# A one-core decoder step: larger rows in the weight loads, matmul transposes in the sample rounds, and bookkeeping moved on the vector engine

**Profiler page.** The page is one execution under the profiler, slowest core; times in us unless marked ns, Lnnn a source line. Parts: engine busy times, 40 slices in busy tenths (PEclk is TensorE's granted clock), DMA queues, the critical chain, the costliest instruction groups (busy, mean ns, idle before and its releaser), DMA issues. The chain is left out here.

```text
span 1641.9 us, 21752 instructions
## 1 busy us (share of the span) xinstructions
PE 1487.1 (91%) x8310; PEld 698.9 (43%) x8310; DVE 706.8 (43%) x1676; ACT 340.9 (21%) x607; POOL 87.5 (5%) x126
## 2 busy tenths in 40 slices
PE   3999999877777978799999999999999999999996
PEld 3568777655555744233333333333333333333332
DVE  2263333366666354544343342342342342442443
ACT  3014121156454111111111111111111111111110
POOL 2200000222200110000000000000000000000001
PEclk9998899977677997899999999999999999999999
DMA  9773832433311384899999999999999999999994
GB/s 334 255 288 110 337 109 83 154 128 129 127 42 64 122 290 152 322 410 409 410 410 410 410 409 410 409 410 409 410 410 409 410 409 410 409 410 409 410 410 165
DMA packets 145171, 501.84 MB, mean 306 GB/s; under 512 B 6352, under 2 KB 12292, under 8 KB 144855
## 3 DMA queue, kind: packets, MB, share of 16 engines
q1 hardware_dynamic: 134832, 463.07, 72.2%
q0 software_dynamic: 10288, 38.08, 6.6%
HBM read 495.56 MB, written 9.15 MB: 307 GB/s over the span
## 5 line engine op out<-in xcount | busy, mean ns | idle before, releaser
L1086 PE MATMUL bank_v<-arena 128*64 128x512 f32 (+16 forms) x5232 | 870.7, 470 | 91.3 <-DVE arena L1580 22.0
L1086 PEld LDWEIGHTS bank_v<-arena 128*64 128x64 f32 (+7 forms) x5232 | 377.0, 144 | 546.8 <-issue 414.7
L1086 PE MATMUL bank_s<-arena 128*64 128x512 f32 (+3 forms) x1936 | 479.6, 560 | 0.8 <-DVE arena L834 0.8
L1086 PEld LDWEIGHTS bank_s<-arena 128*64 128x64 f32 (+3 forms) x1936 | 184.8, 151 | 248.7 <-issue 220.3
L899 DVE TENSOR_SCALAR arena<-bank_v 128x512 f32<-128x512 f32 x32 | 22.1, 692 | 422.8 <-PE bank_v L1086 422.6
L913 DVE TENSOR_TENSOR arena<-bank_v,arena 128x512 f32<-128x512 f32 (+1 forms) x192 | 123.4, 682 | 148.9 <-PE bank_v L1086 148.9
L1090 PE MATMUL bank_s<-const_tables,arena 32*128 32x32 f32 (+3 forms) x683 | 111.4, 293 | 17.4 <-DVE arena L906 8.6
L918 DVE TENSOR_TENSOR x_rows<-x_rows,arena 128x512 f32<-128x512 f32 (+1 forms) x192 | 123.8, 684 | 3.3
L1090 PEld LDWEIGHTS bank_s<-const_tables,arena 32*128 32x128 f32 (+3 forms) x683 | 79.4, 146 | 88.3 <-DVE arena L906 40.3
L985 ACT ACTIVATE arena<-arena 128x512 f32<-128x512 f32 x32 | 20.2, 631 | 458.6 <-DVE arena L899 458.6
L2085 ACT ACTIVATE arena<-bank_s 64x256 f32<-64x256 f32 (+8 forms) x152 | 79.6, 523 | 103.4 <-PE bank_s L1090 95.4
(11 more groups left out here) (106 smaller groups left out, 568.5 us busy)
## 6 DMA issues: line engine op xcount, KB each, us to landing
arena<-in_w_gu SPq DMA_DIRECT2D x128, 2048.0 KB, 18.2
arena<-in_w_dn SPq DMA_DIRECT2D x64, 2048.0 KB, 18.7
arena<-in_w_ada SPq DMA_DIRECT2D x12, 2048.0 KB, 10.8
arena<-in_w_in SPq DMA_DIRECT2D x10, 2048.0 KB, 15.3
arena<-in_state_win_kv POOLq DMA_DIRECT2D x8, 512.0 KB, 6.8
arena<-in_w_out SPq DMA_DIRECT2D x2, 2048.0 KB, 21.2
out_win_sample<-in_state_win_kv POOLq DMA_DIRECT2D x1, 4064.0 KB, 27.4
x_rows<-in_x_prompt POOLq DMA_DIRECT2D x4, 512.0 KB, 8.9
```

The costliest lines, as they stand in the source:

```text
L1086: return pe.matmul(out, l, r, start=first, stop=last)
```

**Timings so far.**

| What | us |
|---|---|
| median of 3 runs | 1636.12 |
| lowest, highest | 1635.35, 1638.73 |
| the profiled execution | 1643.8 |
| its span, first to last instruction | 1641.9 |
| PE busy in the span | 1487.1 (91%) |
| DVE, ACT, POOL busy | 706.8, 340.9, 87.5 |

**Task.**

```python
mod = silu(c) @ w_ada + b_ada                  # 9 rows x 6 parts of 1024 columns
h = rmsnorm(x) * (1 + scale1) + shift1         # parts 0 and 1
z = h @ w_in + b_in                            # two token mixers from one projection
# A: mLSTM matrix memory, 4 heads; B: sparse attention, 8 heads, 2 key groups
#    for the samples: compressed, selected and window keys out of a paged cache
x = x + gate1 * (sigmoid(ga) * up_m + sigmoid(gb) * up_a) @ w_out
h2 = rmsnorm(x) * (1 + scale2) + shift2
x = x + gate2 * top4_of_32_experts(h2)         # w_gu: 32 x 1024 x 2048, w_dn: 32 x 1024 x 1024
```

**Change tried.** It has nine edits.

1. A chunk of `w_ada` is 512 rows by 1024 columns; a part takes two chunks, accumulated in one bank (`ada_part`). The order of the parts between the projections changes with it.
2. POOL counts itself into the barrier before the rounds early (`left_early`) and only later waits for the others (`joined`).
3. In `turn(r)` of the rounds, transposes become plain matmuls with the identity, 64 columns wide, placed so that the two rows of a pair land on the two halves of the partitions. Each engine then copies a group in two copies of 128 partitions, reading with a step of 8 words and writing runs.
4. In `norm(r)` ACT adds eps itself and reads the bank; two one-element activations ahead of it and behind it bring the tables.
5. The split of the expert biases moves out of the merging to the residuals.
6. The bookkeeping of the overflow blocks moves behind the first five expert blocks, which DVE has written out.
7. `w_gu` is loaded in four chunks of 256 rows by 2048 columns, and a partition takes neighbouring rows, so that its run is 4096 fp32 in `w_gu` and in `w_dn`. PE frees a chunk of `w_gu` after each quarter.
8. To fit that, the expert inputs are transposed with columns taken 2 or 4 apart (`turn(bank, rows, per)`).
9. In the tail DVE adds three of the six pieces.

```diff
-STAGE1 = [("row", 1), ("row", 2), ("row", 3), ("ada", 8), ("ada", 9), ("row", 0), ("ada", 10), ("col", 0), ("ada", 11),
-          ("col", 1), ("ada", 4), ("ada", 5), ("ada", 6), ("ada", 7)]
+STAGE1 = [("row", 1), ("row", 2), ("row", 3), ("ada", 4), ("row", 0), ("col", 0), ("ada", 5), ("col", 1), ("ada", 2), ("ada", 3)]
...
+        def left_early(eng, who):
+            barriers[who] = barriers.get(who, 0) + 1
+            eng.nop().then_inc(sem("stage_left"), 1)
+        def joined(eng, who):
+            eng.wait_ge(sem("stage_left"), 5 * barriers[who])
...
-                return kt_(A["w_ada"][0][:, n * 512:(n + 1) * 512])
+                rows = slice(tag[2] * 512, tag[2] * 512 + 512)
+                return kt_(A["w_ada"][0][rows, n * D:(n + 1) * D])
...
+            def ada_part(part):
+                b = fill(pe, "v", ("ada", part))
+                n = 32 if part < 2 else 9
+                for half in range(2):
+                    w = weights(pe, ("ada", part, half))
+                    for t in range(4):
+                        for j in range(4):
+                            last = mm(b[32 * j:32 * j + n, 0:256], csil[:, 4 * half + t, 0:n], w[:, t, j * 256:(j + 1) * 256],
+                                      (half, t) == (0, 0), (half, t) == (1, 3))
...
-            def turn(bank, rows):
+            def turn(bank, rows, per):
                 for j in range(4):
-                    last = tr(ebank(bank)[:, j * P:(j + 1) * P], rows[:, j * P:(j + 1) * P])
+                    c = j // per * per * P + j % per
+                    last = tr(ebank(bank)[:, j * P:(j + 1) * P], rows[:, c:c + (P - 1) * per + 1:per])
...
+                for k in range(4):
+                    pe.wait_ge(sem(f"expert_weights_{k}"), 16 * e + 16)
+                    w = W[k].rearrange("p (t n) -> p t n", t=2)
+                    for t in range(2):
                         for q in range(2):
                             for c in range(2):
+                                last = mm(beside(q, c), xT[:, 2 * k + t, :], w[:, t, q * D + c * 512:q * D + (c + 1) * 512], False, k == 3 and t == 1)
                     last.then_inc(sem("gu_filled"), 1)
...
-                if m == 4:
-                    ve.wait_ge(sem("bias_loaded"), 48)
-                if m in (4, 5, 6):
...
+            ve.wait_ge(sem("bias_loaded"), 48)
+            bias_part(0)
             residual(2, 0)
             residual(2, 1)
+            bias_part(1)
+            bias_part(2)
+            rows2(0)
...
-            blocks(ve, ve_block)
+            ve_block(0)
+            over_blocks()
+            ve_block(1)
+            over_experts()
+            for i in range(3):
+                ve_block(2 + i)
+                over_rows(i)
+            blocks(ve, ve_block, 5)
...
+                for half in range(2):
+                    if 2 * i + half > 2:
+                        hs = slice(half * 512, half * 512 + 512)
+                        tt(fin[0:n, i, hs], fin[0:n, i, hs], x[0:n, i, hs], add, "y_rows_late")
...
             def load_chunk(k, e):
-                r0 = (k // 2 if k < 4 else k - 4) * 512
                 if k < 4:
-                    src = wg[bass.ds(e, 1), r0:r0 + 512, (k % 2) * D:(k % 2 + 1) * D]
+                    src = wg[bass.ds(e, 1), k * 256:(k + 1) * 256, :]
                 else:
-                    src = wd[bass.ds(e, 1), r0:r0 + 512, :]
+                    src = wd[bass.ds(e, 1), (k - 4) * 512:(k - 3) * 512, :]
-                sp.dma_start(dst, src.rearrange("o (t p) n -> p (o t) n", p=P)).then_inc(sem(f"expert_weights_{k}"), 16)
+                sp.dma_start(eslots[k], src.rearrange("o (p t) n -> p (o t n)", p=P)).then_inc(sem(f"expert_weights_{k}"), 16)
...
-                        sp.wait_ge(sem("gu_filled"), 2 * e1 - 1 + k // 2)
+                        sp.wait_ge(sem("gu_filled"), 4 * e1 - 3 + k)
...
-                        for q in range(4):
-                            m, par = 2 * m2 + q % 2, q // 2
-                            last = tr(b[:, q * P:(q + 1) * P], tv[m][:, par, kind * P:(kind + 1) * P])
+                        for g in range(2):
+                            for q in range(2):
+                                for par in range(2):
+                                    c = kind * P + g * DH
+                                    last = mm(b[par * DH:(par + 1) * DH, (2 * g + q) * P:(2 * g + q + 1) * P],
+                                              tv[2 * m2 + q][:, par, c:c + DH], ident, True, True)
...
-                        for par in range(2):
-                            copy(cTs[0][par * DH:(par + 1) * DH, g, m2 * 32:(m2 + 1) * 32, :],
-                                 b[g * DH:(g + 1) * DH, par * 256:(par + 1) * 256].rearrange("p (s u) -> p s u", u=8),
-                                 VD if (g, par) == (1, 1) else None)
+                        copy(cTs[0][:, g, :, m2 * 32:(m2 + 1) * 32], b[:, g * 256:(g + 1) * 256].rearrange("p (s u) -> p u s", u=8),
+                             VD if g else None)
...
             def window(r):
+                act(near[0:1, 0:1], K("one", 1), ACT.Sqrt)
...
             def norm(r):
-                se.wait_ge(sem("kc_var"), 2 + r)
-                act(t2, t2, ACT.Sqrt, "kc_root")
+                b = got(("kc_mean", r))
+                act(t2, b[:, 0:P], ACT.Sqrt, SD, bias=K("eps"))
+                act(near[0:1, 1:2], K("one", 1), ACT.Exp)
...
+            left_early(pool, "pool")
             pool.wait_ge(sem("cache_index"), 1)
...
-            barrier(pool, "pool")
+            joined(pool, "pool")
```

More of the change, by code:

```diff
@@ L359, in program @@
         rows85 = take(P)
-        quarters_of = take(4, P)
+        quarters_of = take(2, 256)
         assert at[0] <= HEADS
@@ L407, in program @@
         st4 = take(16)
+        near = take(2)
         qTr = take(2, 32)
@@ L737, in rounds, with blocks @@
                     between(r)
-        def blocks(eng, body):
-            with eng.Fori(0, NEXP) as e:
+        def blocks(eng, body, first=0):
+            with eng.Fori(first, NEXP) as e:
                 body(e)
@@ new lines, in over_experts @@
+            def over_experts():
+                tt(o3(tmp32b), o3(tmp32), K("expert").unsqueeze(1).to_broadcast(full), mul)
+                red(bfi, o3(tmp32b), add)
+                copy(over_e, bfi, "over_known")
+                ts(ohx[0:96, NEXP:NBLK], bfi[0:96, :], K("expert_mod", 96), ALU.is_equal)
+                tt(o3(tmp32b), o3(tmp32), ovs.unsqueeze(1).to_broadcast(full), mul)
+                red(rnd64, o3(tmp32b), add)
+                tt(rnd64, K("over_id"), rnd64, sub)
+                ts(rnd64, rnd64, float(CAP), mul, float(CAP), add)
@@ L1024, in pool_late @@
                 for half in range(2):
+                    if 2 * i + half > 2:
+                        continue
                     hs = slice(half * 512, half * 512 + 512)
@@ L1109, in _ @@
             after(pe, "v", "cT")
-            def ada_chunk(n):
-                w = weights(pe, ("ada", n))
-                b = fill(pe, "v", ("ada", n))
-                nc_ = 32 if n < 4 else 9
-                for t in range(8):
-                    for j in range(4):
-                        last = mm(b[32 * j:32 * j + nc_, 0:P], csil[:, t, 0:nc_], w[:, t, j * P:(j + 1) * P], t == 0, t == 7)
-                filled("v", last)
-                used(("ada", n), "v")
-            def ada_turn(n):
-                after(pe, "v", ("ada", n))
-                b = fill(pe, "v", ("adaT", n))
-                filled("v", tr(b[:, 0:P], quarters_of[:, n, :]))
@@ L1126, in _ @@
-            for n in range(4):
-                ada_chunk(n)
-                if n == 0:
-                    pe.wait_ge(sem("small_loads"), 16 * L1_SMALL)
-                    b = fill(pe, "s", "cols")
-                    filled("s", tr(b[:, 0:85], rows85[0:85, :]))
-                if n >= 1:
-                    ada_turn(n - 1)
-            ada_turn(3)
+            def ada_part(part):
[7 more added lines that the diff above has]
+                                      (half, t) == (0, 0), (half, t) == (1, 3))
+                    if half == 0:
+                        halves_done[0] += 1
+                        chunk_last[("ada", part, 0)] = ("half", halves_done[0])
+                        last.then_inc(sem("half_filled"), 1)
+                filled("v", last)
+                used(("ada", part, 1), "v")
@@ new lines, in ada_turn @@
+            def ada_turn(part):
+                after(pe, "v", ("ada", part))
+                b = fill(pe, "v", ("adaT", part))
+                for a_ in range(2):
+                    last = tr(b[:, a_ * P:(a_ + 1) * P], quarters_of[:, part, a_ * P:(a_ + 1) * P])
+                filled("v", last)
+            halves_done = [0]
+            ada_part(0)
+            pe.wait_ge(sem("small_loads"), 16 * L1_SMALL)
+            b = fill(pe, "s", "cols")
+            filled("s", tr(b[:, 0:85], rows85[0:85, :]))
@@ L1649, in ada_turned @@
```

(15 more changed lines are left out.)

161 lines of the change are left out of this document (74 added, 87 removed).

**Effect.** The kernel now needs 3.8% less time.

| | before | changed |
|---|---|---|
| median, us | 1637.2 (4 runs) | 1575.67 (4 runs, 1571.06 to 1579.07) |
| ratio | | 0.9623, 95% interval 0.9589 to 0.9657 |
| the profiled execution, us | 1643.8 | 1571.06 |
| PE busy in the span, us | 1487.1 (91%) | 1477.4 (94%) |

What follows compares the result with a forecast made beforehand. Early expert blocks were taken as PE-bound, late ones as DMA-bound. Gains 34.7 + 27 + 3.8 + 1.0 + 1.8 = 68.3 off 1643.8 give 1575.5, less 7.7 makes 1568 us; range 1556 to 1580, all bounds 1552 to 1597.

Steps and rivals of the forecast that it cites:

- The expert blocks, rate and regimes: Expert blocks: 16 KB runs raise loads from 410 to 429 GB/s, PE's 29.66 us a block holds throughout; gain 34.7 us.
- rival A: Expert blocks: the rate stays at 410 GB/s and DMA still sets the period; 18 us lost, 1586 us; chance 0.17.
- D: Expert loads: 16 KB runs could bring a lower rate; at 380 GB/s slower by 27 us, 1663 us; chance 0.05.
- Edit 6: Expert block 0: moving DVE's bookkeeping behind blocks 0 to 4 removes PE's wait of 8.58 us.
- Edit 8, "I take nothing": Expert blocks: transposes reading with a step cost nothing; at most 1.24 us a block.
- Rival B: Expert blocks: stepped reads double half the transposes' time, 20 us, 1588 us; up to 40 us, 1608; chance 0.12.
- The rounds: Rounds: `turn` falls from 10.8 to 8.4 us, -9.6 in four; `compress` keeps its clock, 8 us more.
- C: Rounds' `turn`: the small matmuls do not overlap, 29 us over four rounds, 1597 us; chance 0.08.
- The norm: Norm of the rounds: an earlier table load shortens PE's wait by 0.4 us each, -1.6 (bounds 0 and 7).
- Merging, "I take -3.8": Merging: without the bias split PE's 8.01 us wait for DVE goes, `w_out` is late next; -3.8 us (bounds 2 and 8).
- The ends: Start and tail: faster first `w_ada` loads give -1.0 us, sharing POOL's six additions with DVE about 1.8.
- The base: Whole kernel: the median of the runs lies 7.7 us below the profiled execution, taking 1575.5 to 1567.8 us.

Runs made afterwards that it cites:

- experiment 8: The changed kernel with the rounds' `turn` put back to fp32 transposes of 128 columns and four copies per group: median 1594.05 us.

**Why the prediction was right, point by point.**

- **The expert blocks, rate and regimes: right, shown.** 429 GB/s was the step's figure, and 429 was measured with nothing else in the way. Undoing the layout, length and freeing together, costs 23.8 us net (rival A had a loss of 18); A and D are out.
- **Edit 6: right, shown.** 8.58 us forecast, 8.8 by undoing it.
- **Edit 8, "I take nothing": mis-sized.** The step costs 0.036 us a weight load, 0.09 us of a block's period and 3.0 us in all. Rival B named it and had its price seven times too high: only the load grows, by 8 x 0.036 = 0.29 us a block, and 0.09 of it reach the period. With the 0.15 us of the five written-out blocks (0.7 in all), this is nearly the whole of the 4 us by which the blocks fell short.
- **The barrier: right**, 7.9 for 7.7, read from the trace; it was not undone by itself.
- **The rounds: right in size.** Turn and clock were given 9.6 + 8 = 17.6; undoing edit 3 costs 17.8 to 20.6. The parts differ: turn 7.39 us instead of 8.4, `compress` as foreseen, and 2 to 4 us given back elsewhere, so the sum is nearer than its parts. The further 6.1 us from before (228.9) to experiment 8 (222.9) hold 2.2 us of faster `compress` at a higher clock (0.80 against 0.77 over the rounds); the rest stays open. C is out: groups of sixteen take 0.87 us, start to start.
- **The norm: wrong, -1.6 forecast, about 0 found.** PE's four waits behind it sum to 11.8 us before and 11.7 after. The step had the path wrong: it put the table load and the root on the way to PE. In rounds 1 to 3 DVE comes to the root only when it is through with units of the prompt attention, 1.70 us after the root's end in round 1 before and 2.97 after, so an earlier root shortens nothing. In round 0 DVE does wait for the root, and the wait is no shorter either (2.82 us against 2.72).
- **Merging, "I take -3.8": the step that failed**, below its own bounds. That `w_out` is late next was right. Mis-sized was its landing: the step had the two halves 4.9 us apart and the second some 24 us into the stage, and PE gets it at 26.6 to 27.8, as POOL's loads share the transfer engines with it. In the first profile, where it came at 26.6, the 1.4 us won were lost again to the clock.
- **The ends:** tail 1.9 for 1.8. The start's 1.0 can't be seen: the heads begin at 178.2 to 184.9 us in the profiles of the changed kernel and its variants, around the 181.7 of before; the first projection begins at 39.1 to 41.0 us in them, at 40.74 before.
- **The base.** I took the 7.7 us by which the profiled execution lay above the median as a constant; in the changed kernel it lies 4.6 us below. The heads of the first execution were slow by 7.6 us against the second. Without them the profiled pair shows 65.1 us, the medians 61.5, for 68.3 forecast; 1568 came out 8 us too low. That the profiled pair's 72.7 us lie so near 68.3 is in part luck: the heads, given nothing, and the rounds' 5.3 us beyond their forecast make up for 4.0 us missing in the blocks, 3.9 in the merging and 0.8 at the start.

**What to carry to other kernels.**

Fit the transfer rate to two run lengths of the trace before trusting a saturated share: both lengths here read 1.03 to 1.05, and the fit foretold two further rates (to 1 GB/s, with some luck). Where a wait is taken away in a stage whose transfers are saturated, add up all loads of the stage, whichever queue issues them: what comes late next is whatever shares with it. Before shortening what one engine hands to another, look at whether the other is waiting for it or busy with something else. And cut both profiles into stages before taking a difference, since one stage of the same kernel moved by up to 10 us between executions.

**What the hardware showed that was not expected.**

- PE's weight load of a 128x128 fp32 block takes 0.105 us from neighbouring columns and 0.141 with a step of 2 as of 4. By the Trainium skill ("SBUF — State Buffer", Specifications) a line of 16 bytes wants two hits, which a step of 2 gives; that does not make it free here: no difference between the two steps shows.
- The heads, the same matmuls in the same order, took 131.6, 134.9, 138.1 or 141.3 us in different executions, steps of 3.2 to 3.3 us, with the mean granted clock from 0.96 down to 0.89.
